# All eight split units of w_o kept on chip for both token halves

**Profiler page.** The page is one execution under the profiler, slowest core; times in us unless marked ns, Lnnn a source line. Parts: engine busy times, 40 slices in busy tenths (PEclk is TensorE's granted clock), DMA queues, the critical chain, the costliest instruction groups (busy, mean ns, idle before and its releaser), DMA issues.

```text
span 1245.0 us, 26568 instructions
## 1 busy us (share of the span) xinstructions
PE 1175.4 (94%) x9397; PEld 851.9 (68%) x9398; DVE 569.1 (46%) x956; ACT 333.6 (27%) x641; POOL 535.3 (43%) x530
## 2 busy tenths in 40 slices
PE   4899999999999899898999999998989999899997
PEld 3599999999999899786755555544445555455552
DVE  3285676659568868347643422221112222122134
ACT  3522322322333451455121121211111111111122
POOL 2144444445448244650164445443344544444520
PEclk9899999999999999999999999998989999899999
DMA  9954345424421232839579999999999999999887
GB/s 294 328 176 149 89 147 160 149 86 152 152 84 34 68 101 85 274 99 369 223 297 386 404 402 413 412 412 416 413 413 410 408 414 389 411 416 410 341 321 270
DMA packets 157355, 341.67 MB, mean 274 GB/s; under 512 B 14935, under 2 KB 107683, under 8 KB 131689
## 3 DMA queue, kind: packets, MB, share of 16 engines
q1 hardware_dynamic: 137624, 300.77, 64.7%
q0 software_dynamic: 16656, 34.14, 7.2%
q10 hardware_dynamic: 3025, 6.07, 1.4%
HBM read 326.41 MB, written 33.30 MB: 289 GB/s over the span
## 4 chain that ended last, share of the span: by engine, by line
PE 72%; DMA 12%; DVE 6%; issue 6%; POOL 2%; SPq 1%; ACT 1%; DVEq 0%; POOLq 0%; ACTq 0%
PE ps L1867 23%; DMA w<-in_w_dram 10%; PE ps L1881 10%; PE ps L1588 9%; PE ps L1589 8%; PE ps L1590 8%; DMA ring<-in_w_ada_dram 2%; PE ps L1875 2%; PE ps L1940 1%; PE ps L1601 1%; PE ps L1973 1%; PE ps L1731 1%; PE ps L1530 1%; PE ps L1735 1%; PE ps L1732 1%
## 5 line engine op out<-in xcount | busy, mean ns | idle before, releaser
L1867 PE MATMUL ps<-w,xe 128*64 (+1 forms) x3136 | 380.5, 394 | 20.0 <-DMA w<-in_w_dram 18.2
L1867 PEld LDWEIGHTS ps<-w,xe 128*64 128x64 f32 x3136 | 223.5, 137 | 171.0 <-issue 56.7
L562 POOL TENSOR_TENSOR wsplit<-ring,wsplit 128x1024 fp32r<-128x1024 f32 x72 | 175.6, 2439 | 253.1 <-ACT wsplit L710 221.4
L1588 PE MATMUL ps<-h_s_hi,wsplit 128*128 128x260 f32 x960 | 272.4, 284 | 0.0
L1590 PE MATMUL ps<-h_s_hi,wsplit 128*128 128x260 f32 x960 | 270.8, 282 | 0.0
L1589 PE MATMUL ps<-h_lo_m_hi,wsplit 128*128 128x260 f32 x832 | 234.7, 282 | 0.0
L1450 DVE TENSOR_TENSOR rs<-sg,ps 128x128 f32<-128x128 f32 x98 | 28.2, 288 | 367.3 <-ACT sg L1037 367.3
L1588 PEld LDWEIGHTS ps<-h_s_hi,wsplit 128*128 128x128 f32 x960 | 180.6, 188 | 6.9 <-issue 5.9
L1881 PE MATMUL ps<-w,eactT 128*64 (+1 forms) x784 | 184.9, 592 | 0.0
L1590 PEld LDWEIGHTS ps<-h_s_hi,wsplit 128*128 128x128 f32 x960 | 180.8, 188 | 0.0
L1589 PEld LDWEIGHTS ps<-h_lo_m_hi,wsplit 128*128 128x128 f32 x832 | 156.6, 188 | 0.0
(11 more groups left out here) (342 smaller groups left out, 1414.0 us busy)
## 6 DMA issues: line engine op xcount, KB each, us to landing
w<-in_w_dram SPq DMA_DIRECT2D x192, 1024.0 KB, 21.1
ring<-in_w_in_dram SPq DMA_DIRECT2D x56, 512.0 KB, 3.8
ring<-in_w_ada_dram SPq DMA_DIRECT2D x8, 2048.0 KB, 9.2
ring<-in_w_ada_dram SPq DMA_DIRECT2D x8, 1024.0 KB, 26.5
ring<-in_w_o_dram SPq DMA_DIRECT2D x16, 512.0 KB, 4.2
ring<-y_rows SPq DMA_DIRECT2D x4, 2048.0 KB, 18.3
ring<-in_w_out_a_dram SPq DMA_DIRECT2D x8, 512.0 KB, 3.6
ring<-in_w_out_b_dram SPq DMA_DIRECT2D x8, 512.0 KB, 3.6
```

The source lines that it names most:

```text
L562: pool.tensor_tensor(wsplit[:, b, 1], raw[raw_slot], wsplit[:, b, 0], ALU.subtract).then_inc(S["w_lo"], 1)
L1588: mm(ps[:, bank + h, 0:HT], wsplit[:, b, 0, k, :], hi[:, k, p:q], start=(k == 0), stop=False)
L1867: ins = mm(ps[a * STRIP:(a + 1) * STRIP, 2 + f, 0:2 * P], xe[:, k, a * STRIP:(a + 1) * STRIP], w[a][:, f, k], start=(k == 0), stop=(k == C ...
```

**Starting point.**

| | us |
|---|---|
| median of 3 runs | 1245.11 (1244.7 to 1246.17) |
| the profiled execution | 1246.77 |
| its span | 1245.0 |
| PE busy | 1175.4 (94%) |
| DVE, ACT, POOL busy | 569.1, 333.6, 535.3 |
| data moved by DMA | 341.67 MB, mean 274 GB/s |

**Task.**

```python
def layer(x, c, st_a, st_b, p):
    ...
    t, new_a, new_b = token_mixer(h, st_a, st_b, p)      # ends in  m @ p['w_o']
    x = x + gt1 * rmsnorm(t, p['g_post1'])
    h = rmsnorm(x, p['g_pre2']) * (1 + sc2) + sh2
    f = lax.map(lambda hs: moe_tokens(hs, p), h)          # router, top-8 of 64 experts, shared expert
    x = x + gt2 * rmsnorm(f, p['g_post2'])
```

**Modification.** w_o is read and split once. Its eight split units stay in place: units 0 and 1 in wsplit, 2 to 5 in a new area `kept` over cv_lo and va_lo, 6 and 7 in two areas of the ring. Half B takes them in the order 6, 7, 0, 1, ..., so that the ring's parts come free first. SP's loads 24 to 31, ACT's and POOL's splits of units 80 to 87 are gone, and with them PE's wait for them. POOL waits for the last m_lo before unit 73, ACT for the output DMAs before unit 78. Slot 4 is no longer loaded between units but after 15 products; slot 3 and the w2 part of slot 2 after 12, and the w3 part of slot 2 after unit 79 is split. The sums of A2 stand one product earlier. Two more moves: gather(1) stands right behind gather(0), and three of the four k of one `shared_up` stand behind the router sums instead of ahead of them.

```diff
+        kept = parts(("before_kept", 2 * R, F32), ("kept", 8 * UNIT, F32R))[1][:, :].rearrange("p (b a k n) -> p b a k n", b=4, a=2, k=C)
...
-        w_turn = [(wsplit[:, b, 0], wsplit[:, b, 1]) for b in range(2)] + [(w3_hi, w3_lo)]
+        w_kept = [(t[:, b, 0], t[:, b, 1]) for t, n in ((wsplit, 2), (kept, 4)) for b in range(n)]
+        w_kept += [(last6[:, 0], last6[:, 1]), tuple(last7)]
...
+        turn_of_B = (6, 7, 0, 1, 2, 3, 4, 5)
+        item = list(range(C)) + list(turn_of_B)
...
-                       12: ["B1 3", "A2 2", "A2 3", "A2 4"], 13: ["B1 4", "A2 5", "A2 6", "A2 7"], 14: ["B1 5", "all A2"], 15: ["B1 6"]}
+                       12: ["B1 3", "A2 4", "A2 5", "A2 6", "A2 7"], 13: ["B1 4", "all A2"], 14: ["B1 5"], 15: ["B1 6"]}
...
-            for k in range(4 * C):
-                w = (w_out_a, w_out_b, w_o, w_o)[k // C]
+            for k in range(3 * C):
+                w = (w_out_a, w_out_b, w_o)[k // C]
...
-                elif k in (23, 25):
-                    up_weights(3, 4, (((w1, 0), (w3, 1))[(k - 23) // 2],))
-                elif k == 27:
-                    down_weights(3, 4)
-            sp.wait_ge(items_used, 88)
+            sp.wait_ge(S["w_lo"], 80 + NU)
+            up_weights(1, 2, ((w3, 1),))
+            sp.wait_ge(items_used, 72 + C + 4)
             sp.wait_ge(out_done, 16 * 6)
             up_weights(2, 3)
             down_weights(2, 3)
-            up_weights(1, 2, ((w3, 1),))
             down_weights(1, 2)
+            sp.wait_ge(items_used, 72 + C + 7)
+            up_weights(3, 4)
+            down_weights(3, 4)
             sp.wait_ge(S["x1_dve"], 2 * C)
...
-            for n in range(72, 88):
-                hi, lo = w_turn[(n - 72) % 3]
+            for n in range(72, 80):
+                hi, lo = w_kept[n - 72]
+                if n == 73:
+                    pool.wait_ge(S["m_lo_dve"], C)
                 pool.wait_ge(S["w_hi"], n + 1)
...
-                gather(p + 1, 1 - u)
+                if not first or p > 0:
+                    gather(p + 1, 1 - u)
...
             gather(0, 0)
+            gather(1, 1)
             shared_gated(1)
...
+                if n == 78:
+                    act.wait_ge(out_done, 16 * 6)
+                act.activation(w_kept[n - 72][0], raw[k % 4], ACT.Copy).then_inc(S["w_hi"], 1)
...
-                if u < 2 * C - 3:
+                if u < C - 3:
                     split_ahead(75 + u)
...
+                elif u == 12:
+                    root("A2")
                 elif u == 13:
-                    root("A2")
-                elif u == 14:
                     root_rows("A2")
...
-                pe.wait_ge(S["w_lo"], 72 + u + NU + 1)
+                if u < C:
+                    pe.wait_ge(S["w_lo"], 72 + u + NU + 1)
...
-            shared_up(0, 1, "A", 0, 4)
+            shared_up(0, 1, "A", 0, 1)
...
             h2_T(0)
-            shared_up(0, 1, "A", 4, C)
+            shared_up(0, 1, "A", 1, C)
```

More of the change, by code:

```diff
@@ L83, in build_program @@
                         ("wsplit", 4 * UNIT, F32R))
+        k_areas = parts(("before_k", RAW0, F32), ("last7_lo", UNIT, F32R), ("raws", 3 * UNIT, F32), ("last7_hi", UNIT, F32R),
+                        ("before_last6", 4 * UNIT + 512, F32), ("last6", 2 * UNIT, F32R))
+        last7 = [k_areas[n][:, :].rearrange("p (k n) -> p k n", k=C) for n in (3, 1)]
+        last6 = k_areas[5][:, :].rearrange("p (a k n) -> p a k n", a=2, k=C)
         ring = sb("ring", [P, RING, SLOT])
-        w3_hi, w3_lo = (t[:, :].rearrange("p (k n) -> p k n", k=C) for t in parts(
-            ("before_w3", 2 * R + SLOT, F32), ("w3_hi", UNIT, F32R), ("w3_lo", UNIT, F32R))[1:3])
+        kept = parts(("before_kept", 2 * R, F32), ("kept", 8 * UNIT, F32R))[1][:, :].rearrange("p (b a k n) -> p b a k n", b=4, a=2, k=C)
         x_areas = parts(("xpad", 2 * R, F32), ("cv_lo", R, F32R), ("va_lo", R, F32R), ("m_lo", R, F32R))
@@ L302, in build_program @@
         stat_bank = {"A1": 6, "A2": 4, "B1": 3, "B2": 4}
-        stats_after = {0: [], 8: ["A1 7"], 9: ["B1 0", "all A1"], 10: ["B1 1"], 11: ["B1 2", "A2 0", "A2 1"],
-                       12: ["B1 3", "A2 2", "A2 3", "A2 4"], 13: ["B1 4", "A2 5", "A2 6", "A2 7"], 14: ["B1 5", "all A2"], 15: ["B1 6"]}
+        stats_after = {0: [], 8: ["A1 7"], 9: ["B1 0", "all A1"], 10: ["B1 1"], 11: ["B1 2", "A2 0", "A2 1", "A2 2", "A2 3"],
+                       12: ["B1 3", "A2 4", "A2 5", "A2 6", "A2 7"], 13: ["B1 4", "all A2"], 14: ["B1 5"], 15: ["B1 6"]}
         for u in range(1, C):
@@ L308, in build_program @@
         squares_after = {u: [f"A1 {u}"] if u < C else [f"B1 {u - C}"] for u in range(2 * C)}
-        squares_after[10] += ["A2 0", "A2 1"]
-        squares_after[11] += ["A2 2", "A2 3", "A2 4"]
-        squares_after[12] += ["A2 5", "A2 6", "A2 7"]
+        squares_after[10] += [f"A2 {c}" for c in range(4)]
+        squares_after[11] += [f"A2 {c}" for c in range(4, C)]
         last_stats = ["B1 7", "all B1"] + [f"B2 {c}" for c in range(C)] + ["all B2"]
@@ L889, in split_ahead @@
                 act.wait_ge(w_raw[k % 4], 16 * (8 + k // 4 + 1))
-                act.activation(w_turn[(n - 72) % 3][0], raw[k % 4], ACT.Copy).then_inc(S["w_hi"], 1)
+                if n == 78:
+                    act.wait_ge(out_done, 16 * 6)
+                act.activation(w_kept[n - 72][0], raw[k % 4], ACT.Copy).then_inc(S["w_hi"], 1)
             split_ahead(74)
@@ L902, in square_of @@
                     act.wait_ge(S["stat_mm"], stat_no[f"{s} {c - 4}"])
-                act.activation(scr[:, c % 4, a:b], (tT if s[1] == "1" else xT)[:, c, a:b], ACT.Square).then_inc(S["sqd"], 1)
+                src = xT[:, c, a:b] if s[1] == "2" else tT[:, turn_of_B[c] if s == "B1" else c, a:b]
+                act.activation(scr[:, c % 4, a:b], src, ACT.Square).then_inc(S["sqd"], 1)
             def root(s):
```

5 lines of the change are left out of this document (3 added, 2 removed).

**Estimate beforehand.** The chain is 72% TensorE, so PE's waits count; later expert passes lean on DMA. Terms 1.7 + 1.1 + 0.9 + 1.0 - 0.1 + 1.0 = 5.6 us take the median from 1245.11 to 1239.5 us; range 1235.5 to 1245.0.

**After the run.** New time over old: 0.9929, so faster.

The changed kernel took 1236.42 us (median of 4 runs, 1234.15 to 1238.33), the kernel before 1244.90 us in runs beside it; the ratio is 0.9929 with a 95% interval of 0.9911 to 0.9946. The gain is 8.5 us. The forecast had said 5.6. A second set of runs of the same kernel gave 1235.81 us and again 0.9929 (0.9915 to 0.9942).

The account below looks back on a forecast made before the run.

Parts of the forecast that it names:

- the likeliest case: Whole kernel: all terms together bring the median to 1239.5 us, own range 1237 to 1242; chance 57%.
- Term A: Entry to the w_o stage: DVE's last additions run unblocked by POOL, u=1 starts 2.1 us earlier; 1.7 us after clock loss.
- I expect the clock to fall as now: Behind PE's remaining 2.1 us wait at the w_o entry: 2.6 us of low clock in all, 0.4 us taken off.
- Term B: Half A's statistics: without POOL's subtractions DVE's residual ends sooner and PE's two waits for squares go; 1.1 us.
- Term C: Half B's root: PE's wait shrinks from 1.93 to 1.0 us, gaining 0.9, and the clock fall behind it goes, 1.0 us.
- Term D: Router: sums start about 0.75 us earlier, but PE has the same work up to the ranks; -0.1 us.
- Term E: First expert pass: pass 1's gather is issued earlier, so PE's 0.98 us wait for DVE goes; 1.0 us.
- DVE's transpose of pass 1 without a wait for its gather: Sign for the first expert pass: rows land by 627.6, before DVE asks, so its 3.72 us wait goes.
- The load order: Weight slots 4, 3 and 2 loaded at other times, all landed by 570, first read at 624.9; price 0.
- the first rival: More clock falls vanish, at 508 and one between 600 and 625, each worth 1.3 to 1.7 us; 1236.5 us; 12%.
- the third rival: Full DMA engines in the expert passes, or another wait just behind, swallow the gain; 1244 to 1245 us; 17%.
- the fourth: Slower: gathers and expert weights meet in another order, two more waits in 840 to 960; 1249.5 us; 9%.

Follow-up runs that it names:

- POOL's wait alone: The kernel before with one edit: POOL waits for the last m_lo before it splits unit 73; 1241.96 us, ratio 0.9976.
- old statistics order: The changed kernel with the two tables of sums and squares, and A2's root, as in the kernel before; 1239.56 us, ratio 0.9964.
- late loads: The changed kernel with the loads of slots 3 and 2 only behind the last product with w_o; 1238.53 us, ratio 0.9950.
- old gather order: The changed kernel with the gather of pass 1 back behind the shared expert's multiplication; 1237.00 us, ratio 0.9943.
- eight subtractions back: The changed kernel with eight POOL subtractions on idle data in half B, DVE waiting for the last before normalising half A; 1242.71 us, ratio 0.9972.
- the kernel before again: The kernel before, unchanged, run once more for a second profile; 1245.18 us, ratio 1.0000.
- gather order alone: The kernel before with only the second gather moved right behind the first; 1242.78 us, ratio 0.9987.
- late loads, again: Second timing of the changed kernel with slots 3 and 2 loaded only behind the last product with w_o; 1237.79 us, ratio 0.9944.

**Why the prediction was right, and where it was off.**

The time fell into the range (1235.5 to 1245.0) on the side that was forecast, but the likeliest case said 1239.5, and 1236.4 lies outside its own range of 1237 to 1242. The excess is 2.9 us, and by the split into rest and clock it is the clock, not the waits. By all runs the rest fell from 1218.8 to 1213.4, 5.4 us, where the terms without their parts for the clock make 2.1 + 1.1 + 0.9 - 0.1 + 1.0 = 5.0; the clock gave 3.2 us (0.9789 to 0.9815), where the forecast had 0.6. With only those 0.6 the time would have been about 1239, by my estimate from these figures. So the terms earned the direction and most of the 5.6 us, and that the time still lay inside the range, 0.9 us from its lower end, with a clock that no term had, was in part luck.

**Term A (1.7 us).** The mechanism was as told: m_lo was there at 502.4, u = 1 began at 504.92, 3.3 us earlier (2.1 from the stage's own start), and POOL's subtraction is what PE waits for, 2.10 us. By itself the term measured 1.7 to 1.9 (POOL's wait alone). In the two profiles of the changed kernel it is only 0.9 to 1.0, since the low clock lasted from 504 to 511, all of u = 1, 6.8 us instead of the 3.4 of before. The step that failed is "I expect the clock to fall as now", and it fails both ways: with the same wait in it, the entry took 8.93 us where the clock did not fall.

**Term B (1.1).** Measured 1.25. No wait for squares is left, and no pair of the residual has a long half. That the cause is POOL's subtractions is shown by putting them back; that it is not the order, by the old order.

**Term C (0.9 and 1.0 for the clock).** The root's wait went from 1.93 to 1.04, and C is 0.89. The clock stayed at 1.00 behind it in both profiles. I had kept 1.0 of the 1.7 us, since the squares of half B "soon become late instead". They did not. From the root to the router sums 2.2 us went, of which D has 0.7, so 1.5 are the clock: the term was 0.5 short. Over all profiles, the clock fell at this place in four of the five with the wait of 1.9 us (not in the one of the old statistics order), and in none of the nine with 1.0 us.

**Term D (-0.1).** The router sums came 0.7 us nearer to the second root, the ranks waited for nothing, and PE gave 0.45 of it back between the sums and the ranks: 1.4 us of products moved in there, and waits of 0.24 and 0.30 us left. Net +0.2, within the bounds. Behind the ranks two waits changed and about cancel: the one for ACT at L1830 grew from 0.61 to 1.09 us, and the first for DVE at L1855 shrank from 0.77 to 0.23.

**Term E (1.0).** PE's wait is gone, 1.0 us, both in the changed kernel and alone. The reason given was half wrong: the rows landed 7.5 us after the start of their last issue, not 2.8, with the DMA engines at a share of 0.98 to 1.02 from 618 to 622 us (before: 0.37 to 0.48 from 630 to 634), and DVE still waits 2.09 us for them. The sign "DVE's transpose of pass 1 without a wait for its gather" did not come true. It was early enough only just: DVE's operation behind it ends at 625.81, and PE starts L1889 at 625.86.

**The load order (0).** No run puts it into the kernel before, but the rows of pass 0 were there in time in that kernel, so it had nothing to gain there. In the new kernel it is worth 1.0 to 1.3 us, as the late loads show: without it the sum would have lost that much.

**What no term had.** The changed kernel's w_o stage began 1.2 us earlier than in the first profile of before. Over all profiles of both codes it begins between 497.8 and 500.2, and nothing ahead of it differs; I had taken off 1.7 us for the profiled execution and so covered it. And one low stretch less: 3.4 us lost to the clock instead of 5.1. That is the first rival's mechanism and nearly its time (1236.5 us), with one fall gone where it named two; it had 12%. Its argument against itself, that PE still waits 2.1 us at 504, holds: that fall stayed in the changed kernel's profiles, and longer.

**The expert passes** kept the gain, 607.7 us before and 607.9 after from pass 1 on, although the waits for weights came to 19.8 us instead of 18.2, one of them to 6.3. This is below the 3 us at which I would have been wrong, and it isn't the change's doing: the second profile of the kernel before has 20.3 us in 7 waits, the longest 6.3. Neither the third rival nor the fourth came.

In sum, between the traces: 0.9 (A, with its longer low clock), 1.25, 0.9, 0.2 and 1.0, that is 4.3 us; the clock behind the root 1.5; the clock at 610 1.5; the start 1.2; less 0.2 in the expert passes: 8.3 us, the difference of the traces but for rounding. Against the second profile of before the span is only 7.2 us shorter, so the start and the third low stretch belong in part to these executions. What stays open is why the same wait is followed by a fall in one execution and not in the next: at the same entry the clock took 0, 1.7 and 3.4 us in profiles of code that is alike there. The higher mean clock came back in the second set of runs (0.9816, beside 0.9792 for the kernel before), so it goes with the change. That it comes from the shorter waits is borne out at half B's root (term C); for the rest it is my reading and isn't shown. The profiles place 1.7 of the 3.2 us between 490 and 640 us. Outside that window the same sum is 22.1 and 18.7 us before and 18.9 and 20.5 after, too uneven to place the rest.

**What to carry to other kernels.**

Work off the critical path that runs on GpSimd has a price when VectorE stands on the path beside it: look at the rows of the same operation with and without it (2.8 and 0.7 us here), and put the wait, or the work, where the other engine is idle. After such a wait is taken out, put the products that need the late operand last: that shortened the entry by another 1.8 us, as much as the removal. Before a difference of a few microseconds is explained, profile the unchanged kernel twice, and count the time at the lower clock apart from the waits.

**What the runs showed of the hardware.**

The same wait of PE, in the same code, was followed by 0, 3.4 or 6.8 us at a granted clock of 0.50 (2.1 us at 504: 0 in the profile of the old gather order; 3.4 in both of the late loads and in the old statistics order; 6.8 in both of the changed kernel and with the eight subtractions back). Nearly every fall between 500 and 640 stood at a wait of 1.8 us or more; the one at 610 in the kernel before stood behind two of 0.77 and 0.91 us, 1.6 us apart, which no fall followed in three other profiles (the kernel before again, POOL's wait alone, gather order alone). A wait of 2.89 us at 614 (late loads, again) was followed by none, and of the single waits of 1.1 us and less none was.

A VectorE operation with one tensor and a per-token scalar as inputs is held too: L1369 took 1.38 us beside POOL's multiplication and 0.35 elsewhere. VectorE's transpositions were as long beside POOL's gathers (1.11 us, at 624.52) as with POOL idle (1.11, at 636.92, both in the changed kernel).
